# A mixture-of-experts finish: plain scatters added up at the end in place of adding scatters, and the first gathers at the route's end

## The chip, the core and the metric

The kernel runs on one core of one Trainium2 chip. The core has five engines with a queue of instructions each: TensorE (PE; PEld is its weight load), VectorE (DVE), ScalarE (ACT), GpSimd (POOL) and SyncE (SP), which only issues DMAs. DMAs of every queue run on the same 16 DMA engines. The metric is device microseconds of one execution, and kernels are compared by the median of several runs.

## What is computed

One layer of a trunk: a token mixer (attention and a state-space branch), then a hierarchical mixture of experts, then a final RMSNorm. The change lies in the second half:

```python
x = x + hybrid_mixer(...)                        # x2 in the kernel, 1024 tokens x 1024
h = rmsnorm(x, norm_ffn_g)                       # h2
# each token: the best of 4 groups, then the best TOP_K = 2 of its 8 experts, with a gate each
y[t] = sum over the 2 chosen experts e of gate[t, e] * ((silu(h[t] @ w1[e]) * (h[t] @ w3[e])) @ w2[e])
return rmsnorm(x + y, final_g)
```

There are 32 experts with 6 MB of f32 weights each (w1, w3: 1024x512, w2: 512x1024), all of which are read from HBM in every execution.

## The kernel before

Everything is in f32. A product is made of three passes over numbers split into a high and a low part (`hi*hi`, `hi*lo`, `lo*hi`), so each weight is split on the way: ACT writes the high part, DVE the rest. Every stage is a `Block`: the engines run their own lists of instructions, wait for one another by semaphores, and at the block's end all five meet at a barrier. The stages after the mixer are these.

`project_out` runs over 8 tiles of 128 tokens. It makes x2 (which stays in SBUF in the tensor `x2`), h2 and the router's logits. SP stores two tensors for each tile: h2 to `h2_rows` in HBM, and x2 to `sum_rows` in HBM (`store_h2`, line 1799).

`route` turns logits into gates and slots. It is one chain of small DVE instructions, each of which waits for the one before. Each expert gets a block of 128 slots, filled with the tokens that chose it (64 on average), and further blocks stand ready for experts with more. Two tables are built by matmuls on PE: `gather_src`, the token of each slot (out of range for an empty slot), and `slot_gate`, the gate of each slot. For the latter DVE splits the gates into three bf16 parts (lines 2160 to 2166) and PE multiplies them with the slots (line 2068). POOL makes constants at the start and is then idle. SP loads the first six waves of expert weights. (A wave is 1 MB, a sixth of an expert. The ring `weights_raw` holds six.)

`experts` goes over the 32 experts. For expert n PE transposes the gathered rows (`turn_x`, line 2454), multiplies them with four waves (up), and with two waves (down) in the next iteration, so that the ends of one expert lie between the products of the next. SP reloads a slot of the ring as soon as DVE has made its low part. POOL issues both indirect DMAs, in this order: gather of expert n+2, scatter of expert n-1. In the first iteration two gathers stand ahead of that. A gather waits until PE has transposed the rows that lie in its buffer, and since POOL works in order, the gather of expert n+2 also stands behind the scatter of expert n-2. ACT copies the product of an expert out of PSUM, times `slot_gate` (`y_copy`, line 2356). The scatter adds these rows to those of `sum_rows` in HBM, inside the DMA (`compute_op=ALU.add`, line 2320). As two scatters may meet in a row, each one waits for the one before.

`overflow` does the same for blocks beyond one per expert, in a loop that runs as often as the data asks for. In these runs it isn't entered. `finish` loads `sum_rows`, x2 plus both experts' parts by now, in 8 tiles of 512 KB. ACT squares and sums a tile and takes the root (lines 2700, 2704), DVE the reciprocal (2711) and the scaling (2713), and SP stores it (2690).

Of the kernel before, what the change touches and what calls it, by code (L numbers as in the profile page):

```python
# [75 lines left out]
GATE_PARTS = 3  # L76
# [1628 lines left out]
def project_out(nc, c, ps, first, x, merged, x2, h2_rows, sum_rows, logits):  # L1705
# [6 lines left out]
    with ExitStack() as ctx:  # L1712
# [39 lines left out]
        sum_tiles = sum_rows.rearrange("(t p) d -> t p d", p=P)  # L1752
        summed = sem("x2_stored")
# [27 lines left out]
        def _(sp):  # L1781
# [33 lines left out]
            sp.wait_ge(summed, DMA * TT)  # L1815
# [120 lines left out]
def route(nc, c, ps, logits, gates, slot_gate, gather_src, over_expert, weights):  # L1936
# [4 lines left out]
    with ExitStack() as ctx:  # L1941
# [18 lines left out]
        gate_parts = sb("gate_parts", [P, GATE_PARTS, TOPK * TT], BF16)  # L1960
        gate_rest = sb("gate_rest", [P, GATE_PARTS, TOPK * TT])
        in_block_gate = sb("in_block_gate", [P, GATE_PARTS, TOPK * TT, BLOCKS], BF16)
        source_i = sb("source_i", [P, BLOCKS], I32)
# [49 lines left out]
        parts_ready = sem("gate_parts_ready")  # L2013
        gates_ready = sem("slot_gates_ready")
# [11 lines left out]
        def _(pool):  # L2026
# [12 lines left out]
            pool.wait_ge(made, 1)  # L2039

        @block.scalar
        def _(act):
# [5 lines left out]
            act.wait_ge(gates_ready, 1)  # L2048
            act.activation(slot_gate[:, :], ps[:, 4, 0:BLOCKS], ACT.Copy)

        @block.tensor
        def _(pe):
# [12 lines left out]
            pe.wait_ge(parts_ready, 1)  # L2065
            for part in range(GATE_PARTS):
                for j in range(TOPK * TT):
                    last = pe.matmul(ps[:, 4, 0:BLOCKS], at_slot[:, j, :], in_block_gate[:, part, j, :],
                                     start=part == 0 and j == 0, stop=part == GATE_PARTS - 1 and j == TOPK * TT - 1)
            last.then_inc(gates_ready, 1)  # L2070

        @block.vector
        def _(dve):
# [85 lines left out]
            flat_gates = gates[:, :, :].rearrange("p k t -> p (k t)")  # L2159
            then(dve.tensor_copy(gate_parts[:, 0, :], flat_gates))  # L2160
            then(dve.tensor_tensor(gate_rest[:, 0, :], flat_gates, gate_parts[:, 0, :], ALU.subtract))
            then(dve.tensor_copy(gate_parts[:, 1, :], gate_rest[:, 0, :]))
            then(dve.tensor_tensor(gate_rest[:, 1, :], gate_rest[:, 0, :], gate_parts[:, 1, :], ALU.subtract))
            then(dve.tensor_copy(gate_parts[:, 2, :], gate_rest[:, 1, :]))
            for part in range(GATE_PARTS):
# [16 lines left out]
            then(dve.tensor_copy(source_i[:, :], source_f[:, :]))  # L2182
            dve.tensor_scalar(gather_src[:, :], source_i[:, :], UNUSED + SEQ - 1, None, ALU.bitwise_and)
# [35 lines left out]
class ExpertWeights:  # L2219
# [3 lines left out]
    def __init__(self, nc, ctx, w1, w3, w2):  # L2223
        self.raw = ctx.enter_context(nc.sbuf_tensor("weights_raw", [P, RAW_RING, 2, D], F32))
        self.hi = ctx.enter_context(nc.sbuf_tensor("weights_hi", [P, SPLIT_RING, 2, D], F32R))
        self.lo = ctx.enter_context(nc.sbuf_tensor("weights_lo", [P, SPLIT_RING, 2, D], F32R))
        self.loaded = [ctx.enter_context(nc.semaphore(f"wave_loaded{r}")) for r in range(RAW_RING)]
        self.w1 = w1.rearrange("e (w p k) f -> e w p (k f)", k=2, p=P)
        self.w3 = w3.rearrange("e (w p k) f -> e w p (k f)", k=2, p=P)
        self.w2 = w2.rearrange("e (w p k) f -> e w p k f", k=2, p=P)  # L2230

# [17 lines left out]
def experts(nc, c, ps, weights, h2_rows, sum_rows, slot_gate, gather_src):  # L2249
# [7 lines left out]
    with ExitStack() as ctx:  # L2257
# [6 lines left out]
        x_rows = sb("x_rows", [P, RING, D])  # L2264
# [10 lines left out]
        gathered = [sem(f"gathered{s}") for s in range(RING)]  # L2275
        scattered = [sem(f"scattered{s}") for s in range(RING)]
        x_cleared = sem("moe_x_cleared")
# [28 lines left out]
        def _(pool):  # L2306
            def gather(n):
                s = n % RING
                if n >= RING:
                    pool.wait_ge(x_turned, n - RING + 1)  # L2310
                pool.indirect_dma_start(out=x_rows[:, s, :], out_offset=None, in_=h2_rows,
                                        in_offset=bass.IndirectOffsetOnAxis(ap=gather_src[:, n:n + 1], axis=0),
                                        bounds_check=SEQ - 1, oob_is_err=False).then_inc(gathered[s], DMA)
# [12 lines left out]
            for n in range(RING):  # L2326
                gather(n)
# [510 lines left out]
```

## Time and profile before

| | us |
|---|---|
| runs, median (lowest to highest of 3) | 1838.27 (1834.18 to 1839.91) |
| the profiled execution: time / span of its instructions | 1837.03 / 1835.3 |
| first instruction of DVE in `route` | at 1145.83 |
| first instruction of POOL in `experts` | at 1175.67 |
| first instruction of POOL in `overflow` | at 1806.62 |
| first load of `finish` | at 1808.89 |
| busy in the span: PE / DVE / ACT / POOL | 1631.7 / 1029.7 / 880.8 / 392.1 |

Times inside the execution count from the first instruction. So `experts` takes some 631 us, `route` some 30 and `finish` some 26. A busy PE is not a PE at its peak, and an idle engine costs nothing where another one sets the pace; what sets it in a stage is read from the waits of that stage.

### The profile page before, as it was taken

The numbers are of one execution on the slowest core, as the hardware profiler recorded it, in microseconds if no ns is written. First come the engines' busy times: TensorE is split into PE (matmuls) and PEld (weight loads), VectorE is DVE, ScalarE is ACT, GpSimd is POOL, SyncE is SP. The second block draws the span as 40 slices with busy tenths as digits, with TensorE's granted clock in tenths as the row PEclk, the third lists the DMA queues.
The fourth block names the chain that finished last, engine by engine and source line by source line (L and its number), as shares of the span: only waits on it lengthen the run. The fifth ranks groups of instructions, "written<-read, shape, count | busy, mean of one in ns | idle before, by whom it ended". The sixth has DMA issues, their size and how long they took to land. (4 is left out here: it accounts for less than half of the span.)

```text
span 1835.3 us, 20247 instructions
## 1 busy us (share of the span) xinstructions
PE 1631.7 (89%) x7889; PEld 1319.2 (72%) x7889; DVE 1029.7 (56%) x1003; ACT 880.8 (48%) x1020; POOL 392.1 (21%) x266
## 2 busy tenths in 40 slices
PE   6999998889898899699899898299999999999990
PEld 5788886667776688566688687288888777877770
DVE  5100001566555565476543432889888888888872
ACT  5311112455554332354411322278787777777762
POOL 2222222342222242145333000101111111111110
PEclk8999999999999999899899899599999999999995
DMA  5323222000111111273432342589999999999965
GB/s 151 91 91 96 92 69 36 24 22 21 29 47 47 35 52 41 84 203 104 140 110 76 126 138 89 231 309 390 370 378 361 366 354 367 352 355 363 346 207 201
DMA packets 164506, 319.45 MB, mean 174 GB/s; under 512 B 27952, under 2 KB 104880, under 8 KB 155200
## 3 DMA queue, kind: packets, MB, share of 16 engines
q1 hardware_dynamic: 152320, 290.93, 45.2%
q0 software_dynamic: 9216, 16.81, 3.7%
q10 hardware_dynamic: 2880, 10.49, 1.4%
q8 instruction: 60, 0.98, 0.2%
q14 instruction: 30, 0.25, 0.0%
HBM read 292.90 MB, written 42.04 MB: 183 GB/s over the span
## 5 line engine op out<-in xcount | busy, mean ns | idle before, releaser
L2402 DVE TENSOR_TENSOR weights_lo<-weights_raw,weights_hi 128x2048 fp32r<-128x2048 f32 x192 | 438.1, 2292 | 89.6 <-ACT weights_hi L2343 89.3
L2343 ACT ACTIVATE weights_hi<-weights_raw 128x2048 fp32r<-128x2048 f32 x192 | 366.7, 1917 | 118.3 <-DMA weights_raw<-in_w 64.8
L250 PE MATMUL ps<-h_hi,w_hi 128*128 128x512 f32 x768 | 311.2, 405 | 1.2 <-PEq L735 1.2
L250 PE MATMUL ps<-h_lo,w_hi 128*128 128x512 f32 x768 | 305.8, 398 | 0.0
L250 PE MATMUL ps<-h_hi,w_lo 128*128 128x512 f32 x768 | 305.6, 398 | 0.0
L445 POOL TENSOR_TENSOR w_lo<-w_raw,w_hi 128x1024 fp32r<-128x1024 f32 x48 | 117.2, 2442 | 386.1 <-ACT w_hi L441 385.5
L250 PEld LDWEIGHTS ps<-h_hi,w_lo 128*128 128x128 f32 x768 | 145.5, 189 | 35.6
L250 PEld LDWEIGHTS ps<-h_hi,w_hi 128*128 128x128 f32 x768 | 146.4, 191 | 33.2 <-issue 1.3
L2320 POOL DMA_INDIRECT sum_rows<-y_out,gather_src x32 | 61.6, 1926 | 502.9 <-ACT y_out L2356 502.9
L250 PEld LDWEIGHTS ps<-h_lo,w_hi 128*128 128x128 f32 x768 | 146.2, 190 | 31.7
L2473 PE MATMUL ps<-weights_hi,x_hi 128*128 128x512 f32 x512 | 162.2, 398 | 0.0
L2473 PE MATMUL ps<-weights_lo,x_hi 128*128 128x512 f32 x512 | 159.1, 392 | 0.0
L2473 PE MATMUL ps<-weights_hi,x_lo 128*128 128x512 f32 x512 | 157.7, 389 | 0.0
L2473 PEld LDWEIGHTS ps<-weights_lo,x_hi 128*128 128x128 f32 x512 | 96.9, 189 | 20.8
L909 DVE TENSOR_TENSOR probs_t_lo<-ps,probs_t_hi 128x512 fp32r<-128x512 f32 (+1 forms) x80 | 51.0, 637 | 107.7 <-ACT probs_t_hi L990 107.7
L2473 PEld LDWEIGHTS ps<-weights_hi,x_lo 128*128 128x128 f32 x512 | 96.3, 188 | 20.9
L2473 PEld LDWEIGHTS ps<-weights_hi,x_hi 128*128 128x128 f32 x512 | 94.8, 190 | 17.6
L551 ACT ACTIVATE stage<-ps 128x1024 f32<-128x1024 f32 x18 | 18.5, 1028 | 136.3 <-PE ps L250 136.2
L983 ACT ACTIVATE probs<-ps,neg_max 128x128 f32<-128x128 f32 (+3 forms) x64 | 47.5, 742 | 71.4 <-DVE neg_max L895 71.0
L2473 PE MATMUL ps<-weights_hi,g_hi 128*128 128x512 f32 x256 | 79.8, 393 | 1.9 <-DVE g_lo L2413 1.9
L441 ACT ACTIVATE w_hi<-w_raw 128x1024 fp32r<-128x1024 f32 x48 | 50.6, 1054 | 64.0 <-PE ps L250 55.6
L2473 PE MATMUL ps<-weights_hi,g_lo 128*128 128x512 f32 x256 | 79.3, 391 | 0.0
(321 smaller groups left out, 2698.8 us busy)
## 6 DMA issues: line engine op xcount, KB each, us to landing
weights_raw<-in_w SPq DMA_DIRECT2D x256, 512.0 KB, 6.7
weights_raw<-in_w SPq DMA_DIRECT2D x64, 1024.0 KB, 13.0
w_raw<-in_w_in SPq DMA_DIRECT2D x48, 512.0 KB, 4.0
row_sums<-a_rows SPq DMA_DIRECT2D x8, 1024.0 KB, 7.9
gate<-gate_rows SPq DMA_DIRECT2D x16, 512.0 KB, 4.3
gate_rows<-stage ACTq DMA_DIRECT2D x10, 512.0 KB, 2.6
x_all<-in_x SPq DMA_DIRECT2D x8, 512.0 KB, 7.1
silu_z<-stage ACTq DMA_DIRECT2D x8, 512.0 KB, 2.6
```

Source lines behind the costliest of these rows:

```text
L250: ins = pe.matmul(out[n], a, b[n], start=opens, stop=closes)
L441: act.activation(self.hi[:, b % RING, :, :], self.raw[:, b % RING, :, :], ACT.Copy).then_inc(self.hi_done, 1)
L445: pool.tensor_tensor(self.lo[:, b % RING, :, :], self.raw[:, b % RING, :, :], self.hi[:, b % RING, :, :].bitcast(F32), ALU.subtract).then_ ...
L551: act.activation(stage[:, s, :], banks(ps, 2 * (n % RING), 2), ACT.Silu if kind == "silu" else ACT.Copy).then_inc(staged, 1)
L909: dve.tensor_tensor(pt_lo[:, m % RING, cols], ps[:, 4 + m % RING, cols], pt_hi[:, m % RING, cols].bitcast(F32), ALU.subtract).then_inc(pt_ ...
L983: act.activation(probs[:, n % PROBS, 0:cols], banks(ps, 2 * (n % RING), 2)[:, 0:cols], ACT.Exp, bias=neg_max[:, n:n + 1], accum_out=row_su ...
L2320: pool.indirect_dma_start(out=sum_rows, out_offset=bass.IndirectOffsetOnAxis(ap=gather_src[:, n:n + 1], axis=0), in_=y_out[:, s, :], in_of ...
L2343: act.activation(weights.hi[:, s, :, :], weights.raw[:, r, :, :], ACT.Copy).then_inc(w_hi_done[s], 1)
L2402: dve.tensor_tensor(weights.lo[:, s, :, :], weights.raw[:, r, :, :], weights.hi[:, s, :, :].bitcast(F32), ALU.subtract).then_inc(w_lo_done ...
L2473: ins = pe.matmul(out[h], a, b[:, s, part[0], part[1] * HALF:(part[1] + 1) * HALF], start=opens, stop=closes)
```

## The change

- `project_out` no longer stores x2 to HBM.
- `route` no longer makes `slot_gate`: the DVE instructions of lines 2160 to 2166, the 48 matmuls of line 2068 and ACT's copy are gone. It keeps a second table, `scatter_dst`: the row of each slot among 2048 rows, one for each token and choice. POOL clears `x_rows` in `route`, after its constants, and issues the first two gathers there, once `gather_src` is done.
- In `experts` the copy out of PSUM has no gate, the scatter is a plain write into `y_rows` (2048 x 1024, 8 MB in HBM), in which each row is written once, and it does not wait for the scatter before. `overflow` is changed likewise.
- `finish` loads both rows of each token (8 DMAs of 1 MB, all issued first), adds them to x2 in SBUF on DVE, times their gates, and goes on as before, with the scaling of a tile behind the adding up of the next.

```diff
@@ project_out, store_h2
-                sp.wait_ge(added, RING + t + 1)
-                sp.dma_start(sum_tiles[ds(t, 1)].rearrange("a p d -> p (a d)"), row(x2, t)).then_inc(summed, DMA)
...
@@ route, gpsimd
             pool.iota(limits[:, :], pattern=[[P, TT - 1]], base=P, channel_multiplier=0, **f).then_inc(made, 1)
-            pool.wait_ge(made, 1)
+            pool.memset(weights.x_rows[:, :, :], 0.0).then_inc(x_cleared, 1)
+            pool.wait_ge(x_cleared, 1)
+            pool.wait_ge(source_ready, 1)
+            for n in range(RING):
+                weights.gather(pool, n, gather_src)
...
@@ route, vector
-            flat_gates = gates[:, :, :].rearrange("p k t -> p (k t)")
-            then(dve.tensor_copy(gate_parts[:, 0, :], flat_gates))
...
-            for part in range(GATE_PARTS):
-                ins = dve.tensor_tensor(in_block_gate[:, part, :, :], in_block[:, :, :],
-                                        bc(gate_parts[:, part, :], [P, TOPK * TT, BLOCKS], 2), ALU.mult)
-            ins.then_inc(parts_ready, 1)
...
-            dve.tensor_scalar(gather_src[:, :], source_i[:, :], UNUSED + SEQ - 1, None, ALU.bitwise_and)
+            then(dve.tensor_copy(scatter_dst[:, :], source_f[:, :]))
+            dve.tensor_scalar(gather_src[:, :], scatter_dst[:, :], UNUSED + SEQ - 1, None, ALU.bitwise_and).then_inc(source_ready, 1)
...
@@ experts, gpsimd
                 pool.wait_ge(y_ready, n + 1)
-                if n > 0:
-                    pool.wait_ge(scattered[1 - s], DMA * ((n + 1) // RING))
-                pool.indirect_dma_start(out=sum_rows, out_offset=bass.IndirectOffsetOnAxis(ap=gather_src[:, n:n + 1], axis=0),
-                                        in_=y_out[:, s, :], in_offset=None, bounds_check=SEQ - 1, oob_is_err=False,
-                                        compute_op=ALU.add).then_inc(scattered[s], DMA)
+                pool.indirect_dma_start(out=y_rows, out_offset=bass.IndirectOffsetOnAxis(ap=scatter_dst[:, n:n + 1], axis=0),
+                                        in_=y_out[:, s, :], in_offset=None, bounds_check=TOPK * SEQ - 1, oob_is_err=False).then_inc(scattered[s], DMA)
...
@@ experts, scalar
-                act.activation(y_out[:, n % RING, :], banks(ps, 5, 2), ACT.Copy, scale=slot_gate[:, n:n + 1]).then_inc(y_ready, 1)
+                act.activation(y_out[:, n % RING, :], banks(ps, 5, 2), ACT.Copy).then_inc(y_ready, 1)
...
@@ finish
             for t in range(TT):
-                load(sp, t)
+                sp.dma_start(y_tile[:, t, :, :], y_tiles[t]).then_inc(y_loaded[t], DMA)
...
+            def add_up(t):
+                dve.wait_ge(y_loaded[t], DMA)
+                dve.scalar_tensor_tensor(out=x2[:, t, :], in0=y_tile[:, t, 0, :], scalar=gates[:, 0, t:t + 1], in1=x2[:, t, :],
+                                         op0=ALU.mult, op1=ALU.add).then_inc(first_added, 1)
+                dve.wait_ge(first_added, t + 1)
+                dve.scalar_tensor_tensor(out=x2[:, t, :], in0=y_tile[:, t, 1, :], scalar=gates[:, 1, t:t + 1], in1=x2[:, t, :],
+                                         op0=ALU.mult, op1=ALU.add).then_inc(summed, 1)
...
+            for t in range(TT):
+                add_up(t)
+                if t > 0:
+                    scale(t - 1)
+            scale(TT - 1)
```

How that moves instructions is shown at three places. The first is POOL's list from the end of its constants in `route` to the first scatters of `experts`; the branch is the way from one block to the next. Before:

```order
L2037 IOTA tile_no 128x16
L2038 IOTA limits 128x7
L1941 UNCONDITIONAL_BRANCH
L2305 UNCONDITIONAL_BRANCH
L2324 MEMSET x_rows 128x2048
L2311 DMA x_rows<-h_rows,gather_src 128x1024 x4
L2320 DMA sum_rows<-y_out,gather_src 1024x1024
L2311 DMA x_rows<-h_rows,gather_src 128x1024
L2320 DMA sum_rows<-y_out,gather_src 1024x1024
```

And of the change (`h_rows` is the tensor `h2_rows`):

```order
L2027 IOTA tile_no 128x16
L2028 IOTA limits 128x7
L2029 MEMSET x_rows 128x2048
L2213 DMA x_rows<-h_rows,gather_src 128x1024 x2
L1935 UNCONDITIONAL_BRANCH
L2288 UNCONDITIONAL_BRANCH
L2213 DMA x_rows<-h_rows,gather_src 128x1024 x2
L2293 DMA y_rows<-y_out,scatter_dst 2048x1024
L2213 DMA x_rows<-h_rows,gather_src 128x1024
L2293 DMA y_rows<-y_out,scatter_dst 2048x1024
```

The clearing and two gathers moved ahead of the end of `route`; in the loop gathers and scatters alternate as before.

The second place is DVE's list at the end of `route`, before:

```order
L2156 TENSOR_TENSOR in_block_tile<-in_block,tile_no 128x768
L2160 CAST gate_parts<-gates 128x16
L2161 TENSOR_TENSOR gate_rest<-gates,gate_parts 128x16
L2162 CAST gate_parts<-gate_rest 128x16
L2163 TENSOR_TENSOR gate_rest<-gate_rest,gate_parts 128x16
L2164 CAST gate_parts<-gate_rest 128x16
L2166 TENSOR_TENSOR in_block_gate<-in_block,gate_parts 128x768 x3
L2169 TENSOR_TENSOR passed<-over_upto,block_no 128x512
L2171 TENSOR_REDUCE over_f<-passed 128x16
```

And of the change:

```order
L2142 TENSOR_TENSOR in_block_tile<-in_block,tile_no 128x768
L2145 TENSOR_TENSOR passed<-over_upto,block_no 128x512
L2147 TENSOR_REDUCE over_f<-passed 128x16
L2148 TENSOR_SCALAR over_f<-over_f 128x16
L2149 COPY over_f<-over_upto 128x1
```

Eight instructions are gone from the chain; what stood behind them is as it was.

The third place is DVE's list in `finish`, before (the last two of 8 tiles):

```order
L2711 RECIPROCAL final_rstd<-final_root 128x1
L2713 SCALAR_TENSOR_TENSOR total<-total,final_rstd,final_row 128x1024
L2711 RECIPROCAL final_rstd<-final_root 128x1
L2713 SCALAR_TENSOR_TENSOR total<-total,final_rstd,final_row 128x1024
L2650 UNCONDITIONAL_BRANCH
```

And of the change (`x_53` is the tensor `x2`):

```order
L2678 SCALAR_TENSOR_TENSOR x_53<-y_tile,gates,x_53 128x1024
L2681 SCALAR_TENSOR_TENSOR x_53<-y_tile,gates,x_53 128x1024
L2686 RECIPROCAL final_rstd<-final_root 128x1
L2690 SCALAR_TENSOR_TENSOR x_53<-x_53,final_rstd,final_row 128x1024
L2686 RECIPROCAL final_rstd<-final_root 128x1
L2690 SCALAR_TENSOR_TENSOR x_53<-x_53,final_rstd,final_row 128x1024
L2619 UNCONDITIONAL_BRANCH
```

Each tile has two more instructions of the same kind and width on DVE, and the scaling stands one tile behind.

## Rows read from the trace of the kernel before

**Rows 1.** Windows in experts: length, PE, PEld, DVE, ACT, POOL busy, clock, DMA, GB/s.

```profile
1226.91:1280.29 53.38, 53.20 (x252) 44.38 (x251) 48.25 (x28) 42.82 (x31) 8.99 (x7) 1.00 1.01 377
1389.91:1752.57 362.66, 344.63 (x1595) 285.16 (x1595) 303.77 (x172) 271.40 (x191) 56.85 (x39) 0.99 0.98 358
```

**Rows 2.** Waits of PE, then of ACT, in the expert loop: total, times, longest.

```profile
PE ps L2454 <- DMA x_rows<-h_rows,gather_src: 18.8, 16, 2.6
...
ACT weights_hi L2343 <- DMA weights_raw<-in_w: 64.8, 48, 3.1
```

**Rows 3.** One scatter and the next gather: start, duration, instruction, idle before and releaser.

```profile
1466.38 1.95 POOL L2320 DMA_INDIRECT sum_rows<-y_out,gather_src  x1 [15.44 <-ACT y_out L2356]
...
1468.63 1.04 POOL L2311 DMA_INDIRECT x_rows<-h_rows,gather_src  x1 [0.30 <-issue]
```

**Rows 4.** Instructions on x_rows: flight of the gathers, issue to landing.

```profile
DMA to landing us min/median/max: 6.8/11.7/12.4
```

**Rows 5.** DMA by queue in four windows (named in the text): packets, MB, share.

```profile
q0 software_dynamic: 277, 0.57, 27.5%
...
q0 software_dynamic: 144, 0.16, 33.5%
...
q1 hardware_dynamic: 144, 0.52, 50.8%
...
q0 software_dynamic: 5085, 8.77, 10.3%
```

**Rows 6.** Timeline from the route's start to the first product of the experts.

```profile
1145.83 0.18 DVE L2081 COPY group_logits<-logits 128x32 f32<-128x32 f32 x1 [1.49 <-POOL limits L2038]
...
1168.57 0.17 DVE L2160 CAST gate_parts<-gates 128x16 bf16<-128x16 f32 x1
...
1169.37 0.81 PE L2062 MATMUL ps<-in_block_tile,at_slot 128*128 128x48 bf16 x16
...
1172.23 0.69 DVE L2169 TENSOR_TENSOR passed<-over_upto,block_no 128x512 f32<-128x512 f32 x1
...
1175.22 0.19 DVE L2183 TENSOR_SCALAR gather_src<-source_i 128x48 int32<-128x48 int32 x1
1175.67 1.80 POOL L2324 MEMSET x_rows<- 128x2048 f32 x1 [29.88 <-POOLq L1941]
...
1177.63 8.90 DVE L2402 TENSOR_TENSOR weights_lo<-weights_raw,weights_hi 128x2048 fp32r<-128x2048 f32 x4 [2.23 <-ACT weights_hi L2343]
1178.44 2.59 POOL L2311 DMA_INDIRECT x_rows<-h_rows,gather_src  x1 [0.97 <-POOL x_rows L2324]
...
1181.34 1.67 POOL L2311 DMA_INDIRECT x_rows<-h_rows,gather_src  x1 [0.31 <-issue]
...
1188.81 1.23 DVE L2408 TENSOR_TENSOR x_lo<-ps,x_hi 128x1024 fp32r<-128x1024 f32 x1 [2.28 <-ACT x_hi L2350]
...
1191.79 1.20 PE L2473 MATMUL ps<-weights_hi,x_hi 128*128 128x512 f32 x2
```

**Rows 7.** Attention: POOL and DVE side by side; then line 904 whole, ns min/median/max.

```profile
326.27 2.35 POOL L861 TENSOR_TENSOR k_rest<-kv,k_twice 64x1024 fp32r<-64x1024 f32 x1 [0.18 <-POOL k_twice L858]
...
327.15 1.56 DVE L904 TENSOR_SCALAR probs<-probs,inv_sum 128x128 f32<-128x128 f32 x1
...
L904 DVE TENSOR_SCALAR probs<-probs,inv_sum x64: 286/620/2419, 327.1 to 615.6; 128x128 f32<-128x128 f32 x8, 128x256 f32<-128x256 f32 x8, 128x384 f32<-128x384 f32 x8, 128x512 f32<-128x512 f32 x8
```

**Rows 8.** Timeline: POOL's first instruction behind the expert block.

```profile
1806.62 0.95 POOL L2572 MEMSET over_x<- 128x1024 f32 x1 [10.22 <-POOLq L2257]
```

**Rows 9.** The finish: first load on the chain, first and last scaling, SP's last wait.

```profile
1808.89 6.38 DMA total<-sum_rows
...
1817.08 1.28 DVE L2713 SCALAR_TENSOR_TENSOR total<-total,final_rstd,final_row 128x1024 f32<-128x1024 f32 x1
...
1826.83 1.29 DVE L2713 SCALAR_TENSOR_TENSOR total<-total,final_rstd,final_row 128x1024 f32<-128x1024 f32 x1
...
SPq L2650 <- DMA result_dram<-total: 6.0, 1, 6.0
```

More of the change, by code:

```diff
@@ L1702, in _, with project_out @@
                     dve.tensor_tensor(out, gate[:, s, 0, :], gate[:, s, 1, :], ALU.add).then_inc(added, 1)
-def project_out(nc, c, ps, first, x, merged, x2, h2_rows, sum_rows, logits):
+def project_out(nc, c, ps, first, x, merged, x2, h2_rows, logits):
     W_RING = 3
@@ L1814, in _ @@
                 sp.wait_ge(stored[s], DMA * (TT // RING) + DMA)
-            sp.wait_ge(summed, DMA * TT)
         @block.scalar
@@ L1933, in _, with route @@
             logit(TT - 1, 1)
-def route(nc, c, ps, logits, gates, slot_gate, gather_src, over_expert, weights):
+def route(nc, c, ps, logits, gates, gather_src, scatter_dst, over_expert, weights):
     with ExitStack() as ctx:
@@ L2064, in _ @@
             last.then_inc(table_ready, 1)
-            pe.wait_ge(parts_ready, 1)
-            for part in range(GATE_PARTS):
[L2067 to L2070, printed above, removed]
         @block.vector
@@ L2226, in __init__ @@
         self.lo = ctx.enter_context(nc.sbuf_tensor("weights_lo", [P, SPLIT_RING, 2, D], F32R))
+        self.x_rows = ctx.enter_context(nc.sbuf_tensor("x_rows", [P, RING, D], F32))
+        self.h2_rows = h2_rows
         self.loaded = [ctx.enter_context(nc.semaphore(f"wave_loaded{r}")) for r in range(RAW_RING)]
+        self.gathered = [ctx.enter_context(nc.semaphore(f"gathered{s}")) for s in range(RING)]
         self.w1 = w1.rearrange("e (w p k) f -> e w p (k f)", k=2, p=P)
@@ L2230, in __init__, with gather @@
         self.w2 = w2.rearrange("e (w p k) f -> e w p k f", k=2, p=P)
+    def gather(self, pool, n, gather_src):
+        s = n % RING
+        pool.indirect_dma_start(out=self.x_rows[:, s, :], out_offset=None, in_=self.h2_rows,
+                                in_offset=bass.IndirectOffsetOnAxis(ap=gather_src[:, n:n + 1], axis=0),
+                                bounds_check=SEQ - 1, oob_is_err=False).then_inc(self.gathered[s], DMA)
     def load(self, sp, q):
@@ L2246, in load_first_waves, with experts @@
         weights.load(sp, q)
-def experts(nc, c, ps, weights, h2_rows, sum_rows, slot_gate, gather_src):
+def experts(nc, c, ps, weights, h2_rows, y_rows, gather_src, scatter_dst):
     UP = range(UP_WAVES)
@@ L2262, in sem @@
             return ctx.enter_context(nc.semaphore(name))
-        x_rows = sb("x_rows", [P, RING, D])
+        x_rows, gathered = weights.x_rows, weights.gathered
         x_hi = sb("x_hi", [P, RING, KT, P], F32R)
@@ L2306, in _ @@
         def _(pool):
[L2307 to L2313, printed above, removed]
             def scatter(n):
@@ L2644, in _, with finish @@
             each(pe, body)
-def finish(nc, sum_rows, gain, out):
+def finish(nc, x2, gates, y_rows, gain, out):
     with ExitStack() as ctx:
@@ L2707, in _, with scale @@
         def _(dve):
-            dve.wait_ge(gain_loaded, DMA)
-            for t in range(TT):
+            def add_up(t):
[5 more added lines that the diff above has]
+                                         op0=ALU.mult, op1=ALU.add).then_inc(summed, 1)
+            def scale(t):
                 dve.wait_ge(root_done, t + 1)
```

80 lines of the change are left out of this document (31 added, 49 removed).

## The prediction, made before the result was known

> **What bounds the kernel now.** I read the page first, then cut the expert stage into windows, then asked in it who waits for whom, and last read single rows at the ends of the stages. Outside the second half nothing changes, so three places count.
>
> In the expert loop PE is the pace-setter at first: in 53.38 us (three experts, 17.8 us each) PE is busy for 53.20. In the longer stretch behind it, from one scatter to the one 19 experts later, an expert takes 362.66 / 19 = 19.09 us, and PE is idle for 18.0 of 362.66 us, while the DMA engines are at 0.98 [rows 1]. The reader is to see there that weights and PE are nearly in balance. What ends PE's idle time is one thing alone: the landing of the gathered rows, 18.8 us in 16 waits [rows 2]. One expert shows why they are late: POOL issues the gather behind an adding scatter of 1.95 us, and the gather itself takes POOL 1.04 us [rows 3]. Then its rows are in flight, for 11.7 us by the median and 12.4 at most, and for 6.8 at best, when little else is on the queues [rows 4]. So the loop has 18 to 20 us to give, and no more by this way.
>
> At the end of `route` DVE's chain is the path. In `finish` the chain is one landing and then DVE [rows 9].
>
> **The stores of x2 in `project_out`: 0.** SP issues them, and only SP waits for them. The last one moves its bytes between 1134 and 1136.5 (third line of [rows 5]), and DVE's first instruction of `route` comes at 1145.83 [rows 6]. Without that cover it would cost its 1.3 us of moving.
>
> **The route: +4.** The gate's part of DVE's chain goes from 1168.57 to 1172.23, so 3.66 us go. What comes next needs two tables from PE, which are done at 1170.2 and would be asked for at about 1170.5, so nothing new is late there [rows 6].
>
> The clearing of `x_rows` (1.80 us on POOL) now starts right behind the constants, at the moment when DVE begins its chain with a copy [rows 6]. Does it stop DVE? In attention a DVE instruction of line 904, of 128x128 elements and one SBUF input, began while POOL was at work in SBUF. It took 1.56 us and ended at 328.71, right behind POOL's (328.62); the quickest of its line take 0.29 [rows 7]. So an instruction on POOL can hold one on DVE to its own end. I take +1.75, the whole clearing, with 0 as the lower end.
>
> The Trainium skill, "SBUF — State Buffer", section "Who interferes with whom", has a rule that speaks against this edit: VectorE and GpSimd share a pair of ports as an exclusive lock, copies may take it in their two-port mode, and whichever comes second is blocked for the other's whole instruction. By it the clearing costs 1.75 us, without it nothing; line 904 agrees with the rule, though POOL's instruction there was a product of two tensors and no clearing.
>
> So `gather_src` is done at 1175.41 - 3.66 + 1.75 = 1173.5. POOL took 0.97 us from its release to its first gather and then 1181.34 + 1.67 - 1178.44 = 4.57 us for both [rows 6]. That puts the second one's issue at 1177.4 and POOL free at 1179.0. All engines leave a block together, so the expert block can't begin at 1175.67 any more. Nor is it clear that POOL may leave with its DMAs in flight. Behind the experts the last scatter's packets are over by 1800.6 (second line of [rows 5]) and the next block begins at 1806.62 [rows 8]: some 5.6 us go into that end, behind 64 indirect DMAs. The end of `route`, with none behind it, cost 0.3 us (1175.41 to 1175.67). The lower bound is 0.3 us after POOL is free. The upper one is the landing of the second gather, 6.8 us after its issue [rows 4], and 5.6 us more. I take a landing 4.5 us after issue, as DVE and the queues are quiet then (6.8 us was measured beside the weights), and 0.3: the block begins at 1182.2, 6.5 us later than now.
>
> Not all of that reaches PE. The first product starts at 1191.79, 16.1 us after the block's start, held by gather, transposes and the four weight splits of DVE, which end at 1186.53 (10.9 after the start). With the rows already there it goes: splits, `x_lo` of 1.23, transposes of the second expert of 1.6, or 13.8 us in all [rows 6]. The first product then starts at 1196.0, **+4.2**. The ends are -0.5 (1177.5 + 13.8, no hold by the clearing, no wait for landing) and +13.
>
> **The expert loop: -17.** What the adding costs in the DMA engines comes from four windows [rows 5]. The first gathers (1183 to 1188.5): 27.5% of 16 engines over 5.5 us for 139 rows of 4 KB, 0.17 us a row. The last adding scatter alone (1796.9 to 1800.6): 33.5% over 3.7 us for 38 rows, 0.52 us a row. A plain store of 512 KB (1134 to 1136.5): 50.8% over 2.5 us for 128 rows, 0.16. In the loop (1400 to 1740): 10.3% over 340 us for 2141 rows of both kinds, 0.26 on average, so 0.35 for a row that is added if one gathered costs 0.17. I price a plain scatter's row as the store's, 0.16. With 59 rows an expert that saves 59 x 0.19 / 16 = 0.7 us of the 16 engines' time per expert.
>
> For POOL I price a plain scatter as a gather, 1.04 us in place of 1.95; the upper end is no change. So the gather is issued 0.9 us earlier, and the scatter's packets ahead of it go through some 0.8 us faster (four or so rows on each engine): 1.7 us, against waits of 2.6 at the longest and 18.8 / 19 = 1.0 on average [rows 2]. That takes away nearly all of PE's waits. But the weights have to follow: 19.09 x 0.98 - 0.7 = 18.0 us of DMA time per expert, against 17.8 of PE. At 18.0 to 18.35 us per expert the 19 experts save 14 to 21 us. I take 17. The ends are 8 (POOL's time or the rows' price doesn't fall) and 22. The freed wait for the scatter before costs nothing now, as in [rows 3] the scatter follows the copy; and ACT's copy without a gate hides behind PE.
>
> **The experts' end: -2.5.** The last scatter's 38 rows moved for 3.7 us [rows 5]; at a third of the price it is 1.2. The 5.6 us behind it stay. Between 0 and -3.
>
> **The finish: +18.** The first load of 512 KB lands 6.38 us after 1808.89 [rows 9]; one of 1 MB needs 1.3 us more (the store's rate), so DVE starts at 1816.6. For each tile it now has two more instructions of 1.28 us, at 1.32 with the wait between them, beside the 1.39 per tile that it has now ((1826.83 - 1817.08) / 7). So 4.03 x 8 = 32.2, and some 0.25 at the end, where the last root isn't hidden: the last scaling ends at 1849.0 in place of 1828.1. The loads don't limit it (1 MB in 2.5 us). Now the span goes on for 7.2 us after it, of which SP waits 6.0 for stores that queue up [rows 9]. With a store every 4 us the queue is empty, so I take 4.2. End at 1853.2, **+18**; with 6.0 kept +21, with a last store as fast as its moving alone +16.
>
> **Sum.** 4 - 17 - 2.5 + 18 = +2.5 us on a profiled execution of 1837.03, which lies 1.2 below the median of the runs shown. So about 1840 by the median. A difference under 0.3%, 5.5 us, is what a measurement of this kernel can't tell from none.
>
> **Rivals.** *Faster* (0.24): the block's end waits for no landing and the clearing holds nobody (-0.5), PE's waits vanish whole (-22), end -3, finish +17: -8.5, 1830. For it speaks that PE never waits for weights in the loop [rows 2]; against it that ACT already waits for them 48 times. It decides when the gather lands within 17.8 us of the one before.
>
> *Slower* (0.31): the weights become the bound in the loop. ACT's 64.8 us of waits for `weights_raw` [rows 2] say that the ring has little left; with PE faster the queues stay full, a gather still flies 12 us, and only POOL's 0.9 us are won in half of the experts, -8. With +4, -1 and +18 that is +13, 1851. It decides from a saving of under 0.55 us per expert over 19 experts (10.5 us).
>
> *The forecast* (0.45) is a trade: a loop without gather waits pays for a finish that DVE drags out.
>
> Within the slower cases lies a block end of `route` that costs 5.6 us too (+13 there): 1857 at worst. The range, 1827 to 1853, leaves these out, and what is under -11. Chances: faster 0.24, same 0.45, slower 0.31.
>
> **What would show it.** Right: scatters of about 1.0 us on POOL, no or few waits of PE for `x_rows`, experts at 18.0 us; a first instruction of the expert block at 1180 or later, the first copy of `route` at 1.9 us in place of 0.18; 24 wide DVE instructions in `finish`, the last ending 40 us after the first load. Wrong: scatters as long as now, experts at 19 us, or a block that begins before 1178. The largest doubt is the loop, where 17 us rest on prices of rows that no run here has shown.

## The result and the profile after

The changed kernel takes 1826.18 us (median of 7 runs, 1823.77 to 1828.48) where the kernel before took 1838.41 beside it (7 runs, 1834.18 to 1842.48). The ratio is 0.9933, with a 95% interval of 0.9917 to 0.9949: faster by 12 us, or 0.7%. One run of the kernel `combined` below took 2132.74 us at a granted clock of 0.73, where its other four took 1811.35 to 1814.63 at 0.95; medians and ratios leave it out. The forecast was 1840 with a range of 1827 to 1853. The time lies 0.8 us below the range, on the side to which the forecast gave 0.24.

The two profiled spans, 1835.3 and 1822.6 us, divide at marks that both traces have. The forecast's terms stand beside them.

| stretch | before | after | difference | forecast |
|---|---|---|---|---|
| start to the first product of the experts | 1191.79 | 1194.64 | +2.85 | +4 |
| to the issue of the last scatter | 603.06 | 574.87 | -28.19 | -17 |
| to POOL's first instruction of `overflow` | 11.77 | 8.75 | -3.02 | -2.5 |
| to the first load of `finish` | 2.27 | 2.56 | +0.29 | 0 |
| to the end of the span | 26.39 | 41.75 | +15.36 | +18 |
| sum | | | -12.7 | +2.5 |

**The expert loop.** The windows of the changed kernel, cut from scatter to scatter as in [rows 1]; columns as there.

```profile
1230.12:1390.36 160.24, 160.24 (x757) 134.62 (x757) 144.82 (x82) 128.46 (x91) 22.63 (x19) 1.00 1.00 384
1390.36:1728.68 338.32, 338.32 (x1598) 284.23 (x1597) 305.75 (x172) 271.15 (x191) 47.79 (x38) 1.00 1.00 383
```

The second row is the stretch that took 362.66 us before [rows 1]. It now takes 338.32, or 17.81 us per expert, and PE is busy in every microsecond of it. The first nine experts, the first row, take 160.24 us. They took 163.00 before:

```profile
1226.91:1389.91 163.00, 162.19 (x761) 134.87 (x760) 144.78 (x82) 129.10 (x91) 26.92 (x19) 1.00 1.01 374
```

What ACT waits for between the two outer marks, to be held against [rows 2]:

```profile
ACT weights_hi L2312 <- PE ps L2442: 78.5, 112, 1.1
```

Neither a wait of PE for `x_rows` nor one of ACT for `weights_raw` is left; what ACT waits for is PE. One scatter and the gather behind it, then the flight of all gathers, against [rows 3, 4]:

```profile
1461.58 1.50 POOL L2293 DMA_INDIRECT y_rows<-y_out,scatter_dst  x1 [14.99 <-ACT y_out L2325]
1463.39 1.02 POOL L2213 DMA_INDIRECT x_rows<-h_rows,gather_src  x1 [0.30 <-issue]
```

From the instructions on `x_rows`:

```profile
DMA to landing us min/median/max: 4.1/10.1/11.1
```

The DMA queues over the same 19 experts, of before and then of after (packets, MB, share of 16 engines). Those of the gathers and scatters (q0) are the same in both, and those of the weights (q1) differ by 0.5%:

```profile
q1 hardware_dynamic: 27540, 120.20, 87.5%
q0 software_dynamic: 5472, 9.52, 10.4%
```

```profile
q1 hardware_dynamic: 27391, 119.65, 92.0%
q0 software_dynamic: 5472, 9.52, 7.3%
```

Gathers and scatters (q0) used 10.4% of 362.66 = 37.7 us of all 16 engines and now use 7.3% of 338.32 = 24.7. That is 0.68 us less per expert. The weights (q1) used 317.3 and now use 311.3, or 0.32 less, of which 0.08 is the difference in bytes. The rest, engines without a packet, fell by the remaining 5.3 us, or 0.28.

**The end of `route`.** The same places as in [rows 6], and then POOL's drain at the block's end (its shortest, median and longest duration in ns, and when the first and the last began):

```profile
1146.27 1.82 POOL L2029 MEMSET x_rows<- 128x2048 f32 x1
1146.37 1.75 DVE L2067 COPY group_logits<-logits 128x32 f32<-128x32 f32 x1 [1.49 <-POOL limits L2028]
...
1173.66 0.19 DVE L2159 TENSOR_SCALAR gather_src<-scatter_dst 128x48 int32<-128x48 int32 x1
1174.87 1.23 POOL L2213 DMA_INDIRECT x_rows<-h_rows,gather_src  x1 [26.79 <-issue]
1176.41 1.00 POOL L2213 DMA_INDIRECT x_rows<-h_rows,gather_src  x1 [0.31 <-issue]
...
1180.92 7.31 ACT L2312 ACTIVATE weights_hi<-weights_raw 128x2048 fp32r<-128x2048 f32 x4 [26.30 <-PEq L1935]
...
1194.64 1.20 PE L2442 MATMUL ps<-weights_hi,x_hi 128*128 128x512 f32 x2
```

The drain:

```profile
L1935 POOLq DRAIN  x1: 5458/5458/5458, 1175.2 to 1175.2; - x1
```

DVE's copy takes 1.75 us beside the clearing, where it took 0.18. The two gathers landed at 1179.37 and 1180.52, the drain ended at 1180.66, and the expert block began at 1180.9, or 5.2 us later than before.

**The experts' end and the finish**, against [rows 8, 9]: the last scatter of before; of after the last scatter and the next block's first instruction, and the drain between them; then the first load on the chain, DVE's first two additions and the last scaling, and SP's last wait.

```profile
1794.85 1.55 POOL L2320 DMA_INDIRECT sum_rows<-y_out,gather_src  x1 [8.24 <-ACT y_out L2356]
```

```profile
1769.51 0.97 POOL L2293 DMA_INDIRECT y_rows<-y_out,scatter_dst  x1 [7.10 <-ACT y_out L2325]
1778.26 0.95 POOL L2541 MEMSET over_x<- 128x1024 f32 x1 [7.77 <-POOLq L2242]
```

```profile
L2242 POOLq DRAIN  x1: 5121/5121/5121, 1772.9 to 1772.9; - x1
```

```profile
1780.82 7.05 DMA y_tile<-y_rows
```

```profile
1787.89 1.28 DVE L2678 SCALAR_TENSOR_TENSOR x<-y_tile,gates,x 128x1024 f32<-128x1024 f32 x1 [26.01 <-DMA y_tile<-y_rows]
1789.21 1.29 DVE L2681 SCALAR_TENSOR_TENSOR x<-y_tile,gates,x 128x1024 f32<-128x1024 f32 x1
...
1818.26 1.28 DVE L2690 SCALAR_TENSOR_TENSOR x<-x,final_rstd,final_row 128x1024 f32<-128x1024 f32 x1
```

```profile
SPq L2619 <- DMA result_dram<-x: 2.3, 1, 2.3
```

DVE works with no gap over 0.2 us from 1787.89 to 1819.54, 31.65 us, and 3.0 us follow for the last store.

### The profile page after: what moved, and what is told of

It is laid out like the page before. It is cut to its first block and busy times, and to the rows that moved or that the text cites. A ratio compares the mean times of both kernels' runs of the same rounds, so it can differ in the third digit from the quotient of the medians.

```text
span 1822.6 us, 20113 instructions
## 1 busy us (share of the span) xinstructions
PE 1620.3 (89%) x7841; PEld 1316.1 (72%) x7841; DVE 1048.5 (58%) x1011; ACT 879.9 (48%) x1019; POOL 375.8 (21%) x266
## 5 line engine op out<-in xcount | busy, mean ns | idle before, releaser
L2293 POOL DMA_INDIRECT y_rows<-y_out,scatter_dst x32 | 46.8, 1464 | 489.5 <-ACT y_out L2325 489.5
```

The costliest lines, as they stand in the source:

```text
L2293: pool.indirect_dma_start(out=y_rows, out_offset=bass.IndirectOffsetOnAxis(ap=scatter_dst[:, n:n + 1], axis=0), in_=y_out[:, s, :], in_off ...
```

## The experiments

Three questions stood open: what of the change freed the loop, what the early gathers cost, and what the finish could be spared. The part ahead of `route`, where the kernels differ by the stores of x2 at most, ended up to 8.6 us earlier or later from profile to profile (DVE's first copy of `route` between 1144.9 and 1153.5). So profiles are compared stretch by stretch, and sums by medians.

### The adding alone

```diff
-                                        in_=y_out[:, s, :], in_offset=None, bounds_check=SEQ - 1, oob_is_err=False,
-                                        compute_op=ALU.add).then_inc(scattered[s], DMA)
+                                        in_=y_out[:, s, :], in_offset=None, bounds_check=SEQ - 1, oob_is_err=False).then_inc(scattered[s], DMA)
```

> The kernel before with one edit: the scatters of the experts write plainly instead of adding (so sum_rows loses x2 and one expert's part; the adding is left out). The wait for the scatter before, the gate, route and finish stay as before. Theory A (the adding inside the DMA is what held the loop: it takes time of the DMA engines and of POOL): every expert takes 17.81 us as in the changed kernel, no wait of PE for x_rows, the loop 28 us and the experts' end 3 us shorter, so about 1807 us. Theory B (the change's gain in the loop comes from what else it did there: no wait for the scatter before, no gate in ACT's copy, the earlier first gathers): the loop keeps 18.5 to 19 us per expert behind the first ten, 1830 us or more.

Measured: 1812.98 us, ratio 0.9876 (0.9848 to 0.9905). The same 19 experts:

```profile
1392.08:1730.41 338.33, 338.33 (x1598) 284.15 (x1597) 305.71 (x172) 271.39 (x191) 45.59 (x38) 1.00 1.00 382
```

They take what they take in the changed kernel, with the wait for the scatter before, the gate and the late first gathers all in place. From the first product to the last scatter it is 575.6 us, 27.5 less than before, where the whole change won 28.2. Theory B falls: taking the adding out of the DMA is the gain of the loop, but for 0.7 us. By the medians the loop and the end of the stage give 25.6 us; counted from DVE's first copy of `route` on, the two profiles differ by 31.2, about what theory A had.

### The gather ahead of the scatter

```diff
-            for n in range(RING):
+            for n in range(RING + 1):
                 gather(n)
             for n in range(NE + 1):
-                if n + RING < NE:
-                    gather(n + RING)
+                if n + RING + 1 < NE:
+                    gather(n + RING + 1)
```

> The kernel before with POOL's order changed: the gather of expert n+3 is issued ahead of the scatter of expert n-1 in place of behind it, so about 4.4 us earlier (it then waits only until PE has transposed the rows in its buffer). The scatters still add, finish is the short one. Theory A1 (adding rows take so much time of the DMA engines that the weights fall behind): ACT still waits for raw weights, an expert takes 18.5 to 19 us in the long stretch, total 1830 to 1838. Theory A2 (the loop lost time only because the gather left late behind the 1.95 us scatter and PE waited for its landing; the DMA engines had enough to give): no wait of PE for x_rows, 17.81 us for every expert, about 1810 us, faster than both kernels.

Measured: 1835.58 us, ratio 0.9989 (0.9972 to 1.0006), no change that can be told. The gather left even earlier than the expectation said, a whole expert (some 17 us) in place of 4.4, since its buffer had been free for that long. PE has no wait for `x_rows` left, and yet:

```profile
1391.77:1753.47 361.70, 346.52 (x1608) 286.83 (x1607) 301.89 (x172) 267.01 (x191) 55.85 (x38) 1.00 0.98 359
```

What ACT waited for in it:

```profile
ACT weights_hi L2343 <- DMA weights_raw<-in_w: 94.7, 59, 3.5
```

An expert takes 19.04 us as before. ACT's waits for weights have grown from 61.1 us in the same stretch before to 94.7. PE is still idle for 15.2 us, but its waits now end on a product that DVE makes between its low parts of the weights:

```profile
PE ps L2462 <- DVE g_tok L2420: 14.9, 17, 1.0
```

So the late gather, the only thing that stopped PE in [rows 2], did not set the pace. Theory A1 holds in that the weights did; whether the DMA engines are what holds them is asked next.

### What the DMA engines need per expert

Three kernels make PE light, so that it can't set the pace. Each leaves out this pass:

```diff
-                for a, b, opens, closes in ((a_hi, weights.hi, first, False), (a_hi, weights.lo, False, False),
-                                            (a_lo, weights.hi, False, last)):
+                for a, b, opens, closes in ((a_hi, weights.hi, first, False), (a_hi, weights.lo, False, last)):
```

The first is the changed kernel otherwise, the second the gather-first kernel above (adding scatters), the third the changed kernel with its gather moved ahead in the same way.

> The changed kernel with one of the three passes of each expert product left out (low part of the activations times high part of the weights), so PE needs about 12 us per expert; DVE is then busy for 16.1 us per expert, the weights are read as before. Theory C (a DMA share of 1.00 means that the DMA engines are full, as the forecast took it): an expert still takes 17.6 us or more, ACT waits for raw weights. Theory D (the share only shows that packets are always under way; there is rate to spare): an expert takes 16.1 to 16.8 us and the rate rises from 383 to over 405 GB/s.

> The kernel before with the gather ahead of the scatter and one of the three passes of each expert product left out (low part of the activations times high part of the weights). PE needs about 12 us per expert, the scatters add. Theory A1 (with adding scatters the DMA engines alone set 19.04 us per expert): an expert still takes 18.9 to 19.1 us though PE has a third less to do, against 17.68 with plain scatters and the same two passes. Rival (the 19.04 came from PE and DMA taking turns in waiting): it falls to 18.4 or less.

> The changed kernel with the gather of expert n+3 ahead of the scatter of expert n-1, and one of the three passes of each expert product left out (low part of the activations times high part of the weights): the plain counterpart of adding_two_passes. In after_two_passes PE still waited 3.5 us per expert for gathered rows, so its 17.68 us could be the gathers' and not the DMA engines'. If the DMA engines set it: 17.6 to 17.7 us per expert again at a share of 1.00, no wait of PE for x_rows, ACT waiting for raw weights in most waves. If the gathers set it: under 17.3 us, down to DVE's 16.1.

One run each: 1810.77, 1834.08 and 1813.8 us. The 19 experts of each, in that order; behind the first and the third what still waited in it:

```profile
1384.71:1720.70 335.99, 269.14 (x1135) 221.10 (x1134) 301.33 (x172) 265.43 (x191) 47.84 (x38) 0.89 1.01 386
```

```profile
PE ps L2423 <- DMA x_rows<-h_rows,gather_src: 65.7, 19, 5.6
```

```profile
1393.03:1755.17 362.14, 266.50 (x1136) 204.65 (x1136) 302.01 (x172) 266.82 (x191) 55.77 (x37) 0.96 0.98 357
```

```profile
1388.08:1723.83 335.75, 262.68 (x1130) 205.07 (x1129) 301.35 (x172) 265.23 (x191) 46.79 (x37) 0.95 1.00 384
```

```profile
ACT weights_hi L2314 <- DMA weights_raw<-in_w: 70.5, 60, 2.1
```

With a third of PE's products gone, PE is busy for at most 14.2 us per expert and DVE for 15.9. An expert with adding scatters still takes 19.06 us, and one with plain scatters 17.68 and 17.67, whether PE waits for gathered rows (first) or not (third). Theory C holds: a share of 1.00 is full, and 17.67 us is what the DMA engines need with plain scatters. PE needs 17.81. So the change took the loop from one limit to another that lies 0.14 us above what the first had come down to. Where the DMA engines set the pace, the adding costs (362.14 - 335.75) / 19 = 1.39 us per expert, twice what its own packets show (0.68).

### Half of the adding

```diff
-                                        in_=y_out[:, s, :], ..., compute_op=ALU.add).then_inc(scattered[s], DMA)
+                how = {"compute_op": ALU.add} if n % 2 == 0 else {}
+                                        in_=y_out[:, s, :], ..., **how).then_inc(scattered[s], DMA)
```

> The kernel before with the gather ahead of the scatter, and the adding left out for the odd experts (their rows overwrite). If an adding scatter costs the DMA engines 1.37 us more than a plain one (19.05 against 17.68 us per expert where the DMA engines set the pace), the long stretch takes the mean of both, 18.37 us per expert. Rival (the adding costs nothing by itself until the queues overflow, and then all at once): 17.81, or 19.0 still.

One run, 1810.88 us. The 19 experts:

```profile
1387.33:1733.21 345.88, 343.09 (x1612) 287.19 (x1611) 302.58 (x172) 268.33 (x191) 49.82 (x38) 1.00 1.00 373
```

18.20 us per expert lies between the two limits of 17.67 and 19.06, and under their mean of 18.37: adding in half of the scatters costs 0.53 of the 1.39 us. So the rival falls, and the price grows with the number of adding scatters. That it is linear isn't shown.

### The first gathers back in the expert block

```diff
-            pool.memset(weights.x_rows[:, :, :], 0.0).then_inc(x_cleared, 1)
-            ...
-            for n in range(RING):
-                weights.gather(pool, n, gather_src)
...
@@ experts, gpsimd
+            pool.memset(x_rows[:, :, :], 0.0).then_inc(x_cleared, 1)
+            pool.wait_ge(x_cleared, 1)
+            for n in range(RING):
+                weights.gather(pool, n, gather_src)
```

> The changed kernel with the clearing of x_rows and the first two gathers back at the start of the expert block. Theory of the forecast (the clearing holds DVE's first copy for 1.6 us, and the end of route waits until the gathers have landed): route's copy takes 0.18 us again, the expert block begins at about 1172.0 instead of 1180.9, the first product comes 16.1 us later at 1188 instead of 1194.6, so 6.5 us faster than the changed kernel, about 1820 us. Rival (the early gathers give the loop a lead that it needs): the first product is earlier, but PE waits for x_rows come back in the loop and nothing is won.

Measured: 1820.75 us, ratio to before 0.9909 (0.9877 to 0.994); 5.4 us under the changed kernel's median. Its copy, the block's first instruction and the first product:

```profile
1151.03 0.18 DVE L2062 COPY group_logits<-logits 128x32 f32<-128x32 f32 x1 [1.49 <-POOL limits L2028]
...
1177.21 1.80 POOL L2292 MEMSET x_rows<- 128x2048 f32 x1 [26.22 <-POOLq L1935]
...
1193.25 1.20 PE L2442 MATMUL ps<-weights_hi,x_hi 128*128 128x512 f32 x2
```

From the copy to the first product it is 42.22 us here, 48.27 in the changed kernel and 45.96 before: the early gathers cost 6.05 us, and taking away the gate's tables, which the changed kernel also did, had won 3.7. The 19 experts of this kernel take 338.33 us, so the loop needed no lead.

### The clearing on ACT

The gathers as in the last kernel, and in `route`, with no clearing on POOL:

```diff
@@ route, scalar
+            for r in range(RING):
+                act.activation(weights.x_rows[:, r, :], x2[:, r, :], ACT.Copy, scale=0.0)
             act.wait_ge(expd, 1)
```

> The changed kernel with the first two gathers back at the start of the expert block, and x_rows cleared by ACT in route before its first exponential (ACT is idle there) in place of POOL. Expected by the route theory: DVE's first copy 0.18 us, the expert block begins 26.2 us behind that copy, and the first product comes some 14.4 us after the block's start in place of 16.1, so 1.5 to 2 us faster than the version with the clearing in the expert block, about 1819. Rival (the first product waits for the four weight splits of ACT and DVE, not for the gather): no gain over that version.

Measured: 1820.71 us, ratio 0.9902 (0.9873 to 0.9932). The block's start, DVE's four splits of weights, its first low part of the rows, and the first product:

```profile
1173.89 7.31 ACT L2311 ACTIVATE weights_hi<-weights_raw 128x2048 fp32r<-128x2048 f32 x4 [19.52 <-PEq L1935]
...
1175.84 8.90 DVE L2370 TENSOR_TENSOR weights_lo<-weights_raw,weights_hi 128x2048 fp32r<-128x2048 f32 x4 [2.25 <-ACT weights_hi L2311]
...
1184.65 1.22 DVE L2376 TENSOR_TENSOR x_lo<-ps,x_hi 128x1024 fp32r<-128x1024 f32 x1
...
1187.62 1.20 PE L2441 MATMUL ps<-weights_hi,x_hi 128*128 128x512 f32 x2
```

The first product comes 13.7 us behind the block's start (16.0 in the last kernel), 39.9 behind the copy (at 1147.69). The low part waits for the four splits of DVE and not for the gather. The 2.3 us that the profile shows are not seen in the medians, which are equal; 4 and 5 runs don't tell such a difference.

### POOL in the finish

```diff
@@ finish: ACT behind the root, POOL behind ACT, for six of eight tiles
+                    act.activation(x2[:, t - 1, :], x2[:, t - 1, :], ACT.Copy, scale=rstd[:, t - 1:t]).then_inc(normed, 1)
...
+                pool.tensor_tensor(x2[:, t, :], x2[:, t, :], gain_row[:, :], ALU.mult).then_inc(gained, 1)
```

> The changed kernel with finish's scaling of the first six tiles taken from DVE: ACT multiplies with the reciprocal root, POOL with the gain row; DVE keeps the adding, the reciprocals and the last two tiles. Theory F (DVE's 3.9 us per tile are the whole of finish's length): 2.8 us per tile, finish 35 to 36 us in place of 41.75, so about 6 us faster, 1820. Rival (POOL and DVE hold one another, as the clearing held DVE's copy): DVE's two additions take more than 1.28 us each beside POOL's 2.4 us and half or all of it is lost.

Measured: 1831.67 us, ratio to before 0.9963 (0.9946 to 0.9981), so 5.5 us over the changed kernel. The finish takes 45.7 us. One of POOL's products, and DVE's first and second addition of the eight tiles (x8: min/median/max ns), which in the changed kernel take 1277 to 1286:

```profile
1806.25 2.86 POOL L2658 TENSOR_TENSOR x<-x,final_row 128x1024 f32<-128x1024 f32 x1 [0.42 <-ACT x L2686]
```

```profile
L2692 DVE SCALAR_TENSOR_TENSOR x<-y_tile,gates,x x8: 1258/1275/3295, 1791.3 to 1817.3; 128x1024 f32<-128x1024 f32 x8
L2695 DVE SCALAR_TENSOR_TENSOR x<-y_tile,gates,x x8: 1284/2264/3256, 1792.7 to 1820.6; 128x1024 f32<-128x1024 f32 x8
```

The rival holds: six of the sixteen additions, those that meet a product of POOL, take 3.2 to 3.3 us. That is some 12 us more on DVE, against the 8 us of the six scalings that it no longer does. The Trainium skill, "SBUF — State Buffer", section "Who interferes with whom", says that a VectorE instruction with two inputs in SBUF contends with one of GpSimd that reads SBUF; these rows agree, and DVE's copy beside the clearing agrees with its rule on copies.

### The drain at the experts' end

POOL's drain took 5.12 us behind the last landing, in which nothing moved (5.29 before). The first try put drains into the loop:

```diff
                 if n > 0:
                     scatter(n - 1)
+                if n in (8, 16, 24, 30):
+                    pool.drain()
```

> The changed kernel with POOL's wait for the end of all its DMAs (the same drain that stands at a block's end) also placed inside the expert loop, behind iterations 8, 16, 24 and 30. Theory E (the 5.12 us that POOL's drain takes behind the last landing are 0.083 us for each of the 62 indirect DMAs of the block, as 5.29 is for 64): the drain at the end takes 0.2 us, the experts' end 3.9 in place of 8.75 us, the drains in the loop lie in the 15 us in which POOL is idle per expert, so 4.9 us faster than the changed kernel, about 1821. Rival (a drain at the end of the block costs its 5 us however many DMAs stand ahead): no gain, or a loss where a gather leaves late.

Measured: 1839.34 us, ratio 1.0006 (0.9987 to 1.0025). The last drain fell to 0.21 us. But behind iterations 8, 16 and 24 the drain stood ahead of a gather, which left 10 us behind the scatter in place of 1.8, and PE waited:

```profile
1403.21:1752.42 349.21, 342.68 (x1598) 287.40 (x1597) 306.07 (x172) 271.46 (x191) 48.09 (x38) 0.99 0.98 369
```

```profile
PE ps L2425 <- DMA x_rows<-h_rows,gather_src: 6.5, 2, 3.4
```

The two drains that lie in these 19 experts cost 10.9 us: 6.5 are PE's waits, and for the rest PE was busy, at a granted clock of 0.94 and 0.89 in the stretches from scatter to scatter behind the two waits (1.00 in the next ones). So the drain's price at the end is as theory E has it, and the place was wrong. The next kernel has it between a gather and the scatter behind it, and the clearing on ACT:

```diff
                     weights.gather(pool, n + RING, gather_src)
+                if n in (8, 16, 24, 29):
+                    pool.drain()
                 if n > 0:
                     scatter(n - 1)
```

> The changed kernel with the first gathers at the start of the expert block, x_rows cleared by ACT in route, and POOL's drain also placed in the loop, this time between a gather and the scatter behind it (iterations 8, 16, 24 and 29) so that no gather stands behind it. Theory E: 0.083 us per indirect DMA is paid in POOL's idle time, the drain at the end takes 0.3 us, the loop keeps 17.81 us per expert, 4.9 us faster than the version without drains (1820.7), about 1816. Rival: the drains in the loop hold POOL over the next scatter, and what the end gives is lost again.

Measured: 1812.2 us, ratio 0.9858 (0.9839 to 0.9877), 8.5 us under the version without drains. Counted from DVE's first copy of `route` on, the two profiles differ by 4.9 us, of which 4.6 lie at this place. What the rest of the medians' difference is isn't settled; the intervals of the two ratios touch. The drains in the loop and the one at the end:

```profile
L2300 POOLq DRAIN  x4: 10736/11930/13727, 1330.0 to 1703.9; - x4
```

```profile
L2239 POOLq DRAIN  x1: 376/376/376, 1765.6 to 1765.6; - x1
```

The last scatter and the next block:

```profile
1762.24 0.97 POOL L2290 DMA_INDIRECT y_rows<-y_out,scatter_dst  x1 [7.09 <-ACT y_out L2326]
1766.54 0.95 POOL L2542 MEMSET over_x<- 128x1024 f32 x1 [3.33 <-POOLq L2239]
```

From the last scatter to the next block it is 4.30 us, against 8.92 in the version without drains, and the 19 experts keep 338.33.

### PE in the finish

```diff
+        ON_PE = (1, 4, 6)
...
+                for k, (a, rows) in enumerate(((c.ident[:, :], x2[:, t, :]), (diag[:, 2 * i, :], y_tile[:, t, 0, :]),
+                                               (diag[:, 2 * i + 1, :], y_tile[:, t, 1, :]))):
+                    for h in range(2):
+                        last = pe.matmul(ps[:, 2 * i + h, :], a, rows[:, h * HALF:(h + 1) * HALF], start=k == 0, stop=k == TOPK)
```

> The same with finish's adding up of three of the eight tiles moved from DVE to PE (x2 times the identity and both rows times a diagonal matrix of gates, in f32 into PSUM, where ACT squares and DVE scales it). Theory F (DVE's chain is finish's length, and an engine that shares no port with DVE can take part of it): DVE has 7.7 us less to do, finish 36 to 37 us in place of 41.7, 5 us faster than the version without, about 1811. Rival (PE starts cold at 1.2 GHz and its f32 products are too slow): PE's tiles are late, DVE waits for them, and finish stays at 40 us or more.

Measured: 1808.55 us, ratio to before 0.9837 (0.9816 to 0.9857), the fastest of all. The first load and the last scaling:

```profile
1773.70 0.38 SPq L2666 DMA_DIRECT2D y_tile<-y_rows  x1
...
1806.64 1.28 DVE L2720 SCALAR_TENSOR_TENSOR x<-ps,final_rstd,final_row 128x1024 f32<-128x1024 f32 x1
```

The finish takes 37.3 us in place of 41.7, and the medians differ by 3.7. Theory F holds as far as that: DVE's chain was the finish's length, and PE takes part of it, with no wait of DVE that ends on PE, at a granted clock of 0.85 while it adds. But less came of it than the 5 us expected, as DVE now waits for tiles to land. The chain that ends last goes over the loads until 1799.73, and then over DVE's last 8 us:

```profile
1780.21 19.52 DMA y_tile<-y_rows
```

## Why the prediction was wrong

- **The loop is the step that failed**, as the forecast put it: "At 18.0 to 18.35 us per expert the 19 experts save 14 to 21 us. I take 17." An expert takes 17.81, and the 19 save 24.3. That is above the upper end of 22 as well. DMA time of the adding was the right mechanism for the bound; the term "19.09 x 0.98 - 0.7 = 18.0 us" was mis-sized. The row's price was good for the queue's own packets: 0.7 us per expert forecast, 0.68 measured. Missing was what the adding does beside them, some 0.3 us each in the weights' packets and in empty engines. At the DMA engines' limit it costs 1.39 us, so they need 17.67 us and not 18.0, and fall below PE's 17.81. The forecast had a dearer row, 0.52 us for the last adding scatter alone, and took 0.35 from the loop; with 0.52 its sum gives 59 x 0.36 / 16 = 1.3 us. That this comes near 1.39 can be chance, since the queue's own packets fell by 0.68 only.
- **The other 13 experts were taken at nothing.** The loop as a whole gave 28.2 us: 2.8 came from the nine experts ahead of that stretch and 1.1 from what is left. The forecast had looked at the first three of the nine, at 17.8 us each [rows 1]; the later ones were slower already.
- **PE's waits for the gather were read as the cause** ("18 to 20 us to give, and no more by this way"). With them gone the loop took as long as before. The waits of ACT for weights, which the forecast used for its slower rival, were the sign that counted. That rival's price was wrong the other way: with the adding gone the weights don't set the pace.
- **The scatter's time on POOL** was forecast at 1.04 us and is 1.50. It didn't matter, since PE no longer waits for the gather behind it.
- **The route** was right in what holds what: the copy held for the whole clearing, the block's end at the landings, 13.7 us from there to the first product. It came out cheaper, +2.85 us in the spans and +2.3 counted from DVE's copy on, since the first gather took POOL 1.23 us in place of 2.59. The gathers landed 4.5 and 4.1 us behind their issue, against 4.5 in the forecast. Some luck is in that: 4.5 lies under the shortest flight that the forecast had seen (6.8), and the 0.3 us behind the landing was a choice between an end of a block with no indirect DMA behind it (0.3) and one with 64 (5.6). That this time goes with their number is shown only by the drains above.
- **The end of the experts**, -2.5, gave -3.0. What the stores in `project_out` gave can't be told beside the 8.6 us by which that part moves.
- **The finish** was over by 2.6: the first tile came 0.6 us sooner, DVE needed 31.65 us in place of 32.4, and the end behind it was 3.0 in place of 4.2.

So the sum was off by 15 us, of which 11 lie in the loop. The *faster* rival had the sign, by a loop term of -22 that was nearer, but its route term of -0.5 was wrong and its 1830 still too little of a gain.

## What to carry to other kernels

Where one engine's waits end on a transfer and the DMA engines are full at the same time, the waits name a victim; move that transfer earlier, or make the other engine light, before the time is put down to it. A share near 1.00 was a real limit here, but the price of an operation inside the DMA must be taken from the stage's time at that limit and not from its own packets. And an instruction on POOL or a drain that seems to lie in idle time is paid by a DVE instruction that runs beside it (1.75 us in place of 0.18 for the copy), or by what stands behind it in POOL's queue.

## What the runs showed of the hardware that wasn't expected

- POOL's drain at a block's end takes some 0.083 us for each indirect DMA issued since the last one, behind their landing: 5.29 us for 64, 5.12 for 62, 0.38 for 4, 0.21 for 2, and in `route` it ended 0.14 us behind the second of two landings.
- Where the 16 DMA engines set the pace, scatters that add cost 1.39 us more per expert (some 59 rows of 4 KB) than plain ones, about half of it in other queues' packets and in empty engines. Why the others get slower isn't shown.
- POOL's product of two tensors beside a DVE addition stretches it from 1.28 to 3.2 or 3.3 us (six of sixteen).
